# Latent output projection and router in plain float32, with the expert ring moved into the space of their splits

### What is the reference?

```python
def mla_mixer(h, cos, sin, w_down, q_a_norm, kv_a_norm, w_uq, w_ukv, q_norm, k_norm, w_o):
    ...                       # 8 heads, values of 128: o is [256, 8 * 128]
    return o @ w_o            # w_o is [1024, 1024]

def moe_swiglu(h, router, w_gate, w_up, w_down):
    probs = softmax(h @ router)                  # 8 experts
    vals, idx = lax.top_k(probs, 2)
    wts = vals / sum(vals)
    ...
    for e in range(8):                           # w_gate, w_up [1024, 2048], w_down [2048, 1024]
        out = out + gates[:, e:e + 1] * swiglu(ht, w_gate[e], w_up[e], w_down[e])

def first_block(x, ...):      # layer 0: short conv, dense swiglu; layer 1: mla_mixer, moe_swiglu
def second_block(x, mem, ...):  # forgetting attention with pooling, memory attention, dense swiglu
```

### What was edited?

The raw ring and the buffers of the experts are moved by padding. The latent output projection and the router take their operands as they are: `xT_plain`, in the space of `xT_hi`, holds the attention's output and later the normed input of the router, and TensorE does one plain float32 product in place of three. `w_o` and the router weights are not split any more. The router's product is turned round, so that logits come out with tokens on partitions, and their copy and turn fall away. As the last pieces split before the experts are those of `w_uq`, the eight slots in the split rings and the one in `xT_lo` are given to the first expert pieces once the `w_uq` product is done; the order of slots in the ring and in the last expert changes with it.

```diff
@@ -66,7 +66,9 @@
 SLOT_ROWS = LIGHTS * (LIGHT + HEAVY)
-LAST_SLOTS = (*range(16, 19), *range(2, 16), *range(16, 19), 6, 7, 8, 9)
+BACK_SLOTS, SPLIT_SLOTS, XLO_SLOT, MORE_SLOTS, XHI_SLOT = (0, 1), range(2, 10), 10, (13, 14, 15), 18
+RAW_SLOTS = (11, 12, 16, 17)
+LAST_SLOTS = (16, 17, 18, *range(2, 16), 18, *range(2, 8))
 
...
@@ -214,6 +216,7 @@
 
+        sb("to_512", [P, 96])
         raw = sb("raw", [P, RING, CHUNK])
...
@@ -223,6 +226,8 @@
             raw_beside = inner.enter_context(nc.sbuf_tensor("raw_beside", [P, 2, CHUNK], F32))
+        with ExitStack() as inner:
+            xT_plain = inner.enter_context(nc.sbuf_tensor("xT_plain", [P, KD, S], F32))
         xT_hi = sb("xT_hi", [P, KD, S], F32R)
...
@@ -290,8 +294,8 @@
                row_f=[P, 3, 2, T], row_from=([P, 2, T], I32), mix=[P, 2, T],
-               ahead_of=[P, T, E, E], least=[P, E, E], load=[P, 12, E],
-               raw_more=[P, EXPERT_RING - 16, CHUNK])
+               ahead_of=[P, T, E, E], least=[P, E, E], load=[P, 12, E], to_256=[P, 40],
+               raw_more=[P, len(MORE_SLOTS), CHUNK])
         M["y"] = y_in_junk
...
@@ -344,16 +348,23 @@
 
-            views = [M["back"][:, a:a + 2, :].rearrange("p a n -> p (a n)") for a in (0, 2)]
-            views += [raw[:, (MOE0 + s) % RING, :] for s in range(RING)]
-            for s in range(RING):
-                views += [over_hi[:, (MOE0 + s) % RING, :], over_lo[:, (MOE0 + s) % RING, :]]
-            return views + [raw_beside[:, s, :] for s in range(2)] + [M["raw_more"][:, s, :] for s in range(EXPERT_RING - 16)]
+            views = {s: M["back"][:, 2 * s:2 * s + 2, :].rearrange("p a n -> p (a n)") for s in BACK_SLOTS}
+            for r in range(RING):
+                views[SPLIT_SLOTS[2 * r]] = over_hi[:, (MOE0 + r) % RING, :]
+                views[SPLIT_SLOTS[2 * r + 1]] = over_lo[:, (MOE0 + r) % RING, :]
+                views[RAW_SLOTS[r]] = raw[:, (MOE0 + r) % RING, :]
+            views[XHI_SLOT], views[XLO_SLOT] = raw_beside[:, 0, :], raw_beside[:, 1, :]
+            for j, s in enumerate(MORE_SLOTS):
+                views[s] = M["raw_more"][:, j, :]
+            return [views[s] for s in range(EXPERT_RING)]
+
+        def ring_of(slot):
+            return (MOE0 + RAW_SLOTS.index(slot)) % RING
 
         expert_raw = raw_slots()
-        expert_landed = back_landed + [W1.landed[(MOE0 + s) % RING] for s in range(RING)] + [
-            sem(f"expert_landed{s}") for s in range(6, EXPERT_RING)]
-        landings = [0, 0] + [len(range((MOE0 + s) % RING, MOE0, RING)) for s in range(RING)] + [0] * (EXPERT_RING - 6)
+        expert_landed = [back_landed[s] if s in BACK_SLOTS else W1.landed[ring_of(s)] if s in RAW_SLOTS
+                         else sem(f"expert_landed{s}") for s in range(EXPERT_RING)]
+        landings = [len(range(ring_of(s), MOE0, RING)) if s in RAW_SLOTS else 0 for s in range(EXPERT_RING)]
         slot_at, landing_at, owner_before, owners = [], [], [], [None] * EXPERT_RING
...
@@ -385,14 +396,14 @@
                 nc.sync.wait_ge(W1.used, MOE0 + owner + 1)
-            elif n < 2:
+            elif slot in RAW_SLOTS:
+                nc.sync.wait_ge(W1.used, start_of["mla_out"] + RAW_SLOTS.index(slot) + 1)
+            elif slot in MORE_SLOTS:
+                nc.sync.wait_ge(sem("values_in_psum"), before("mla", "values_in_psum") + HEADS)
+            elif slot == XHI_SLOT:
+                nc.sync.wait_ge(sem("moe_product"), 1)
+            else:
                 nc.sync.wait_ge(W1.used, start_of["mla_uq"] + UQ_GROUPS)
-            elif n < 2 + RING:
-                nc.sync.wait_ge(W1.low, MOE0 + n - 2 - RING + 1)
-            elif n < 2 + 3 * RING:
-                nc.sync.wait_ge(W1.used, MOE0 - RING + (n - 2 - RING) // 2 + 1)
-            else:
-                nc.sync.wait_ge(sem("moe_product"), 1)
             nc.sync.dma_start(expert_raw[slot].rearrange("p (k n) -> p k n", k=k), view)\
...
@@ -449,7 +462,8 @@
 
-        ENDS1 = MOE0 if "moe" in parts else min(MOE0, start_of.get({"conv": "ffn1_up", "ffn1": "mla_down"}.get(parts[-1], ""), MOE0))
+        ENDS1 = start_of["mla_out"] if "moe" in parts else min(start_of["mla_out"], start_of.get({"conv": "ffn1_up", "ffn1": "mla_down"}.get(parts[-1], ""), MOE0))
+        LOADS1 = MOE0 if parts[-1] not in ("conv", "ffn1") else ENDS1
         ENDS2 = {"moe": 0, "fox": start_of["mem_q"], "mem": start_of["ffn2_up"]}.get(parts[-1], len(last))
...
@@ -864,22 +878,25 @@
 
-                def split_out(h):
-                    w1.ahead(start_of["mla_out"] + h // 2 - AHEAD)
-
                 attention("mla", HEADS, [(0, P), (P, 3 * P)], lambda t, h: M["q_scale"][:, 0, t, h:h + 1], turn,
-                          lambda h, o: (o[:, h, :], bank[1][:, :S]), split_out, 1)
-                w1.ahead(start_of["mla_out"] + 3)
+                          lambda h, o: (xT_plain[:, h, :], bank[1][:, :S]), None, 1)
 
...
                 h_, rt, rc = M["h"], M["rt"], M["rc"]
-                act.wait_ge(sem("loaded_small"), 96)
-                A_(router_hi[:, :, :], router[:, :, :], ACT.Copy).then_inc(sem("narrow_high"), 1)
-                norm("moe", x, x_ready["moe"], GAIN_OF["moe"], xT_hi, sumsq, root)
+                table(ACT.Sqrt)
+                for b in (0, 2):
+                    act.wait_ge(sem("xT_turned"), before("moe", "xT_turned") + b + 1)
+                    for j in range(2):
+                        k = 2 * b + j
+                        ins = A_(xT_plain[:, k, :], bank[NORM_BANKS["moe"][b]][:, j * S:(j + 1) * S], ACT.Copy,
+                                 scale=g("norm_ffn1", k))
+                    ins.then_inc(sem("moe_xT_scalar"), 1)
+                act.wait_ge(sem(x_ready["moe"][1][0]), x_ready["moe"][1][1])
+                mean_square("moe", x, sumsq, root)
                 A_(M["y"].rearrange("p (h n) -> p h n", h=2), const[:, :HALF].unsqueeze(1).broadcast_to([P, 2, HALF]), ACT.Copy,
                    scale=0.0).then_inc(sem("moe_y"), 1)
-                act.wait_ge(sem("moe_routed"), 3)
+                act.wait_ge(sem("moe_routed"), 2)
                 for t in range(T):
...
@@ -1363,58 +1382,53 @@
 
-                def split_out(h):
-                    w1.ahead(start_of["mla_out"] + h // 2 - AHEAD)
-
-                attention("mla", HEADS, [(0, P), (P, 3 * P)], opposite, turn,
-                          lambda h, o: (o[:, h, :], bank[1][:, :S]), split_out, 1)
+                attention("mla", HEADS, [(0, P), (P, 3 * P)], opposite, turn, None, None, 1)
                 residual("mla", w1, start_of["mla_out"] + 3, True)
...
                 rt, rc, slot_of, gate_of = M["rt"], M["rc"], M["slot_of"], M["gate_of"]
-                dve.wait_ge(sem("narrow_high"), 1)
-                V.tensor_tensor(router_lo[:, :, :], router[:, :, :], router_hi[:, :, :].bitcast(F32), ALU.subtract)\
-                    .then_inc(sem("narrow_low"), 1)
-
-                def copy_product():
-                    dve.wait_ge(sem("moe_product"), 1)
-                    V.tensor_copy(M["logitsT"][:, :], bank[0][:E, :S]).then_inc(sem("moe_routed"), 1)
+                for b in (1, 3):
+                    dve.wait_ge(sem("xT_turned"), before("moe", "xT_turned") + b + 1)
+                    for j in range(2):
+                        k = 2 * b + j
+                        ins = V.tensor_scalar(xT_plain[:, k, :], bank[NORM_BANKS["moe"][b]][:, j * S:(j + 1) * S],
+                                              g("norm_ffn1", k), None, ALU.mult)
+                    ins.then_inc(sem("moe_xT_vector"), 1)
 
...
                                          ties.unsqueeze(2).broadcast_to([P, E, E]), ALU.subtract))
-                    V.tensor_scalar(M["least"][:, :, :], M["least"][:, :, :], 0.5, 1e-37, ALU.is_lt, ALU.mult)
-                    copy_product()
-
-                norm("moe", tie_order)
+                    link(V.tensor_scalar(M["least"][:, :, :], M["least"][:, :, :], 0.5, 1e-37, ALU.is_lt, ALU.mult))
+
+                tie_order()
+                inverse("root", "rinv", before("moe", "rinv") + 1, rinv[:, :], root[:, :])
 
...
 
-                dve.wait_ge(sem("moe_logits"), 1)
+                dve.wait_ge(sem("moe_product"), 1)
                 L = [rt[:, j, :, :] for j in range(20)]
...
 
-                logits = bank[0][:, S:S + T * E].rearrange("p (t e) -> p t e", t=T)
                 ahead_of, least, rank, chosen = M["ahead_of"], M["least"], L[3], L[8]
...
                 for t in range(T):
-                    ins = V.tensor_scalar(L[0][:, t, :], logits[:, t, :], rinv[:, t:t + 1], None, ALU.mult)
+                    ins = V.tensor_scalar(L[0][:, t, :], bank[t][:, S:S + E], rinv[:, t:t + 1], None, ALU.mult)
                 link(ins)
...
                 V.tensor_scalar(chosen, rank, 1.5, None, ALU.is_lt).then_inc(sem("moe_routed"), 1)
-                dve.wait_ge(sem("moe_routed"), 2)
+                dve.wait_ge(sem("moe_routed"), 1)
```

(62 more changed lines are left out.)

### What did one profiled run look like?

The page is one execution under the profiler, slowest core; times in us unless marked ns, Lnnn a source line. Parts: engine busy times, 40 slices in busy tenths (PEclk is TensorE's granted clock), DMA queues, the critical chain, the costliest instruction groups (busy, mean ns, idle before and its releaser), DMA issues.

```text
span 1236.2 us, 18363 instructions
## 1 busy us (share of the span) xinstructions
PE 1197.4 (97%) x7857; PEld 809.0 (65%) x7857; DVE 479.8 (39%) x710; ACT 450.0 (36%) x695; POOL 28.6 (2%) x49
## 2 busy tenths in 40 slices
PE   7999999999999999999999999989999998999998
PEld 6887888888877444435333543433688876888886
DVE  4686555545675410001000000002666664555542
ACT  6646435335685101000200100011675656434430
POOL 4000000000000000000000000010100000000000
PEclk9999999999999999999999999989999999999999
DMA  9745655544446999999999999999952350856430
GB/s 308 255 139 204 198 178 173 195 148 145 156 153 251 420 419 421 421 421 419 421 422 420 420 422 421 420 419 386 347 188 104 137 168 1 273 171 203 171 136 34
DMA packets 88018, 330.89 MB, mean 268 GB/s; under 512 B 5995, under 2 KB 13888, under 8 KB 64384
## 3 DMA queue, kind: packets, MB, share of 16 engines
q1 hardware_dynamic: 85040, 322.35, 68.4%
q0 software_dynamic: 2736, 7.27, 1.7%
q10 hardware_dynamic: 160, 0.07, 0.0%
HBM read 326.26 MB, written 3.41 MB: 267 GB/s over the span
## 4 chain that ended last, share of the span: by engine, by line
PE 91%; DVE 3%; ACT 3%; DMA 1%; issue 1%; SPq 0%; ACTq 0%; DVEq 0%
PE bank L1761 16%; PE bank L1763 16%; PE bank L1762 16%; PE bank L2113 13%; PE bank L2119 9%; PE bank L2172 7%; PE bank L2189 3%; PE bank L2095 2%; DMA raw_over_hi<-in_moe_w_down 1%; PE bank L1856 1%; DVE w_lo L416 1%; PE bank L2152 1%; PE bank L1873 1%; PE bank L1900 1%; PE bank L2209 1%
## 5 line engine op out<-in xcount | busy, mean ns | idle before, releaser
L416 DVE TENSOR_TENSOR w_lo<-raw,w_hi 128x2048 fp32r<-128x2048 f32 (+3 forms) x118 | 258.0, 2200 | 169.0 <-ACT w_hi L411 168.8
L411 ACT ACTIVATE w_hi<-raw 128x2048 fp32r<-128x2048 f32 (+3 forms) x118 | 216.3, 1843 | 165.1 <-PE bank L1763 160.3
L1761 PE MATMUL bank<-w_hi,xT_hi 128*128 128x512 f32 (+2 forms) x672 | 256.5, 382 | 3.0 <-issue 1.5
L1763 PE MATMUL bank<-w_hi,xT_lo 128*128 128x512 f32 (+2 forms) x672 | 253.4, 377 | 0.0
L1762 PE MATMUL bank<-w_lo,xT_hi 128*128 128x512 f32 (+2 forms) x672 | 253.1, 377 | 0.0
L1502 DVE TENSOR_TENSOR e_act<-bank,e_act 128x512 f32<-128x512 f32 x20 | 13.8, 692 | 345.1 <-PE bank L2113 188.7
L1761 PEld LDWEIGHTS bank<-w_hi,xT_hi 128*128 128x128 f32 x672 | 126.8, 189 | 27.0 <-issue 3.7
L1763 PEld LDWEIGHTS bank<-w_hi,xT_lo 128*128 128x128 f32 x672 | 126.7, 188 | 22.9
L1762 PEld LDWEIGHTS bank<-w_lo,xT_hi 128*128 128x128 f32 x672 | 126.9, 189 | 21.8
L895 ACT ACTIVATE eT<-bank 128x512 f32<-128x512 f32 x20 | 11.5, 596 | 157.3 <-PE bank L2152 157.3
L1761 PE MATMUL bank<-w_hi,ffn_hi 128*128 128x512 f32 x176 | 68.7, 390 | 0.0
(11 more groups left out here) (444 smaller groups left out, 1459.4 us busy)
## 6 DMA issues: line engine op xcount, KB each, us to landing
raw<-in_w_gate_up SPq DMA_DIRECT2D x22, 1024.0 KB, 5.2
raw<-in_moe_w_gate SPq DMA_DIRECT2D x15, 1024.0 KB, 23.2
raw_over_hi<-in_moe_w_gate SPq DMA_DIRECT2D x15, 1024.0 KB, 25.7
raw_over_lo<-in_moe_w_up SPq DMA_DIRECT2D x15, 1024.0 KB, 26.3
raw<-in_moe_w_down SPq DMA_DIRECT2D x14, 1024.0 KB, 19.9
raw_over_hi<-in_moe_w_down SPq DMA_DIRECT2D x14, 1024.0 KB, 23.3
raw_over_lo<-in_moe_w_down SPq DMA_DIRECT2D x14, 1024.0 KB, 23.2
raw_over_lo<-in_moe_w_gate SPq DMA_DIRECT2D x13, 1024.0 KB, 26.2
```

The lines of the kernel that those rows point to most:

```text
L411: nc.scalar.activation(w_hi[:, slot, :n], raw[:, slot, :n], ACT.Copy).then_inc(stream.high, 1)
L416: nc.vector.tensor_tensor(w_lo[:, slot, :n], raw[:, slot, :n], w_hi[:, slot, :n].bitcast(F32), ALU.subtract).then_inc(stream.low, 1)
L1761: mm(dst, a_hi, b_hi, start=start, stop=False)
L1763: return mm(dst, a_lo, b_hi, start=False, stop=stop)
```

### What were the times without the change?

| | before |
|---|---|
| time, median of three runs | 1237.94 us (1236.82 to 1239.62) |
| span of the profiled execution | 1236.2 us |
| TensorE (PE) busy | 1197.4 us, 97% |
| VectorE (DVE) busy | 479.8 us, 39% |
| ScalarE (ACT) busy | 450.0 us, 36% |
| DMA moved | 330.89 MB, mean 268 GB/s |

### What happened to the run time?

New time over old: 1.0050, so close to no change.

The changed kernel took 1245.43 us, median of five runs (1240.31 to 1247.40), against 1237.94 us before: the ratio of the runs is 1.0050, with a 95% interval of 1.0032 to 1.0068 (the two medians alone, of five runs each, give 1.0061). It is slower, by 4.9 to 7.5 us in the medians.

What follows compares the result with a forecast made beforehand. The prediction took TensorE to bound the kernel almost everywhere, also where the change acts. It summed 5.4 (projection) - 0.5 (router) - 1.2 (last expert) = +3.7 us to 1241.5 us, range 1234.5 to 1244.5 us.

Steps and rivals of the forecast that it cites:

- the plain products of the projection: Latent output projection: four plain products take 3.5 us per half against 2.85 us for twelve split ones, +5.4 us over eight halves.
- 0.5 us won at the router: Around the router: the copy and turn of the logits, for which TensorE waited 0.51 us, fall away, -0.5 us.
- 1.2 us won in the last expert: Last expert: a lead of two or three pieces from the earlier start removes TensorE's waits for landings, -1.2 us.
- the splits taken off ScalarE and VectorE: Output projection: TensorE hardly waited for these splits, so dropping them pays little; no size given.
- the sixteen small products of the router: Router: they cost about what the 24 split products did, so no time was added for them.
- the pieces that start early: Expert pieces start some 50 us earlier, at 341 us; this removes the last expert's 1.2 us of waits and nothing more.
- the aligned buffers: Raw ring and expert buffers: they act on transfers that do not bound, so nothing was counted for them.
- The strongest rival: Idle of 5.86 us ahead of last expert is a late piece; about 1234 us; faster by over 0.2% given 0.18.

### Why was the prediction right and where it was wrong?

The forecast was 1241.5 us, 3.7 us slower, as a sum of 5.4 us for the plain products of the projection, 0.5 us won at the router and 1.2 us won in the last expert. The kernel came out slower, at 1245.4 us on one chip and 1242.7 us on another, 7.5 and 4.9 us over the kernel before. The second lies in the stated range of 1234.5 to 1244.5 us, the first 0.9 us above it.

**Main cause: more TensorE time in the output projection.** TensorE bounds the kernel there. A half of a weight piece takes twelve split products in 2.85 us or four plain ones in 3.49 us; seven halves up to the end of the projection took 24.58 us before and 29.23 us now, which makes 5.3 us for eight. With the plain projection alone put into the kernel before, the stretch from the first product of the heads to the end of the projection took 58.17 instead of 52.83 us, 5.3 us more, with the router untouched. The forecast's 5.4 us was right, and so was the step that the splits taken off ScalarE and VectorE (9.1 and 14.0 us less busy time) would not pay: from 341 to 409 us TensorE's waits are the same before and after within 0.1 us, but for the one for the copied logits, which falls away. The Trainium skill's page "FP8 and Floating Point Precision", section "TensorE Precision Notes", lists true float32 as four passes through the array; the traces agree, with 0.86 us for a plain product of 512 columns against 0.23 us for one of the three split ones, 3.7 times as long.

**The router's work: right.** The step said that dropping the copy and the turn of the logits pays 0.5 us; from the last transposes to the gathering of rows the time went from 8.57 to 8.08 us.

**The step that failed: the sum was made at full clock.** It took the sixteen small products of the router to cost what the split ones did and stopped there. In time they nearly do (3.5 against 3.1 us), but they have 8 columns each instead of 256, and behind them the granted clock falls to 0.50, 1.2 GHz, in two traces. Where it fell, in the changed kernel without its early start, the way from the router's products to the first expert took 10.08 us; where it held, in the changed kernel, 7.77 us: 2.3 us lost. With the router alone put back the kernel took 1240.91 us (3.8 us over the kernel before), its nine runs all at clocks of 0.996 to 0.998, while eight of ten runs of the changed kernel, on other chips, stood at 0.990 to 0.994. That speaks for the router as the source of this loss. It does not prove it, as the ratios to the kernel before overlap (1.0018 to 1.0038 against 1.0031 to 1.0058).

A second stretch, at the end of the memory attention (1030 us), was at 0.83 over 10 us in both traces of the changed kernel and at 1.00 in that of the kernel before. It costs 1.6 us, and it is in both traced runs at 0.997. Filled with small products it kept full clock, but the products took 1.3 us themselves and the median did not move (1242.55 us). Why it falls there is open: TensorE has the same waits there in both kernels (2.2, 2.2 and 0.7 us), and with the router put back the stretch was at full clock.

The Trainium skill, "TensorE: Matmul & The Clock Gate", section "What's actually happening", says that the clock follows how busy the array has been of late, in two states of 1.2 and 2.4 GHz, and that where it turns varies from run to run; the windows at 0.50 and 1.00 agree with the two states. In this case the profile has TensorE busy for 2.00 of 2.00 us at the router's products, and the clock fell behind them all the same. What no run settles is why the first chip's runs lost 2.7 us more than the second's: no trace exists of a run of the changed kernel at 0.990 to 0.994.

**That the sum fits at an equal clock is in part luck.** At a mean clock of 0.997 the changed kernel takes 1240.3 and 1240.8 us against 1237.1 us, 3.2 to 3.7 us more, and the forecast sum was 3.7 us. But the last expert gained more than forecast (2.9 us instead of 1.2 us), and the stretch at the memory attention took 1.6 us that the forecast did not have. The two errors cancel.

**The last expert: right that the waits go, wrong in size and reason.** The forecast gave the 1.2 us of waits for landings to the pieces that start early, and said that the aligned buffers act on transfers that do not bound. The waits did go, but by the padding: with the two padding buffers alone the kernel before took 1236.09 us, 1.7 us less, the transfers at 425 instead of 420 GB/s and no landing waited for. Around the last expert its trace is 2.0 us shorter than that of the kernel before. The changed kernel gains 2.9 us there; the rest goes with a shorter stretch of lowered clock behind the idle (0.83 from 820 to 830 us against 0.69), which no run separates. With the early start taken away from the changed kernel it took 1242.47 us against 1242.70 us, and nothing waited for a landing either. So the early start buys nothing beyond what the padding gives. The Trainium skill, "DMA: Bandwidth & Descriptors", section "How a descriptor splits into AXI transactions", says that where a descriptor does not start at a multiple of 256 bytes, its first transaction starts at the boundary below, and the bytes in between still cost beats. The 1.2% in rate goes in that direction; but the page speaks of bytes that are fetched, the padding moves where they are written, and no run here shows that alignment is the reason.

**But a lead can be lost.** With the plain projection in the kernel before and the old order of slots, the pieces queued behind raw slots that now came free only at the products; TensorE waited 3.1, 2.9 and 1.5 us for landings and the kernel took 1252.91 us. With the new order of slots and the padding, the changed kernel without its early start waited for no landing; so the two together, which no run takes apart, keep the change from costing 15 us. The forecast did not see this, as it asked only what an earlier start would add.

**The strongest rival fell.** It held the 5.86 us of idle ahead of the last expert to be a piece landing late, and gave about 1234 us. The idle is 5.59 us with the ring well filled, 5.8 us with faster transfers alone, and 5.6 us with the plain projection alone, where TensorE waits for landings elsewhere: it is no landing.

The sum from the traces: 5.3 us (projection) - 0.5 us (router's work) - 2.9 us (last expert, 2.0 us of it by the padding) + 1.6 us (clock lost at the memory attention) = 3.5 us, which fits the 3.4 us that the two traces differ by from the start of the heads on, and the 3.2 to 3.7 us between the times at a mean clock of 0.997. A fall behind the router adds 2.3 us where it comes, which gives 5.8 us against the 4.9 us of the second chip. The 7.5 us of the first chip hold 1.7 us more, which no trace shows.

### What carries over to other kernels?

Three split products can be quicker than one plain float32 product (0.69 against 0.86 us here), and where TensorE bounds, freeing other engines of the splits paid nothing. When a change puts narrow products in place of wide ones, look at the clock granted behind them as well as at their time, and at the clock of every run, not only at the trace of the fastest. Add up a difference place by place: a sum that fits in total can hold two errors. Small products that fill TensorE's waits have to stand where it waits. When a consumer changes what frees a buffer, look for what queues in order behind that buffer.

### What had not been expected of the hardware

- Sixteen products of 8 columns keep TensorE busy by the profile (2.00 of 2.00 us in each window), yet the clock granted behind them fell to 0.50 for about 6.8 us in two traces, and held in two others. What about these products brings it on is open: putting the router back changed their width, their number and their kind together.
- Two padding buffers, of 384 and 160 bytes per partition, raised the rate of 1 MB loads from 420 to 425 GB/s, and from 394 to 404 GB/s in the last expert, whose pieces have shorter rows (2 KB instead of 8 KB). The reason was not tested.
- The same kernel, on one chip, ran at mean clocks from 0.990 to 0.997 and in 1240.3 to 1247.4 us; the kernel before kept within 2.8 us there.
